# Another order of the steps in the mixing stage of a streaming encoder layer

**Trace summary.** One profiled execution on the slowest core, in us unless ns is written; L12 is line 12 of the kernel. 1 busy time (PEld: TensorE's weight loads), 2 busy tenths in 40 slices (PEclk: granted clock), 3 DMA queues, 4 the chain that ended last, 5 costly groups with the idle time before them and its releaser, 6 DMA issues.

```text
span 699.5 us, 8148 instructions; the slowest of 8 cores (693.2 to 699.5 us)
## 1 busy us (share of the span) xinstructions
PE 687.3 (98%) x3071; PEld 515.3 (74%) x3071; DVE 386.5 (55%) x575; ACT 266.7 (38%) x372; POOL 227.7 (33%) x100
## 2 busy tenths in 40 slices
PE   9999999999999999999999999999899999999996
PEld 5878888888888888888887866788677555566564
DVE  4668464645546461111122567848731877877896
ACT  4722223222222223222233535546123544655675
POOL 0135444443534444444334462542346000000000
PEclk9999999999999999999999999999699999999999
DMA  8633333333333233333333775533367999999993
GB/s 237 225 121 90 91 104 85 110 87 97 90 91 92 82 97 90 90 107 84 101 92 111 234 204 142 132 94 108 83 184 228 309 322 338 332 328 341 327 328 111
DMA packets 33911, 114.01 MB, mean 163 GB/s; under 512 B 4432, under 2 KB 5168, under 8 KB 33872
## 3 DMA queue, kind: packets, MB, share of 16 engines
q1 hardware_dynamic: 31936, 110.66, 52.1%
q10 hardware_dynamic: 1936, 2.82, 1.3%
HBM read 112.38 MB, written 1.18 MB: 162 GB/s over the span
## 4 chain that ended last, share of the span: by engine, by line
PE 89%; DMA 5%; DVE 3%; ACT 1%; issue 0%; ACTq 0%; DVEq 0%
PE bank L713 86%; DMA raw<-f 5%; PE norm_bank L713 1%; DVE lev L1665 1%; DVE wL L1323 1%; PE bank L816 1%; DVE lev L1664 1%; PE bank L966 1%; ACT lev L1238 0%; PE bank L959 0%; PE bank L1006 0%; ACT wH L1088 0%; PE bank L923 0%; PE bank L1035 0%; ACT fin_row L1187 0%
## 5 line engine op out<-in xcount | busy, mean ns | idle before, releaser
L707 POOL TENSOR_TENSOR wL<-raw,wH 128x1024 fp32r<-128x1024 f32 (+1 forms) x94 | 225.2, 2402 | 310.0 <-ACT wH L1088 310.0
L1088 ACT ACTIVATE wH<-raw 128x1024 fp32r<-128x1024 f32 (+1 forms) x161 | 167.0, 1045 | 193.2 <-PE bank L713 115.8
L713 PE MATMUL bank<-hH,wH 128*128 128x512 f32 (+2 forms) x360 | 141.6, 393 | 0.0
L713 PE MATMUL bank<-hL,wH 128*128 128x512 f32 (+2 forms) x360 | 140.7, 391 | 0.0
L713 PE MATMUL bank<-hH,wL 128*128 128x512 f32 (+1 forms) x352 | 137.6, 391 | 0.0
L1323 DVE TENSOR_TENSOR wL<-raw,wH 128x1024 fp32r<-128x1024 f32 x67 | 80.4, 1223 | 6.9 <-ACT wH L1088 5.7
L713 PE MATMUL bank<-wH,hO 128*96 128x512 f32 x236 | 82.8, 432 | 0.2
L713 PEld LDWEIGHTS bank<-hH,wH 128*128 128x128 f32 (+1 forms) x360 | 67.6, 188 | 16.4 <-issue 0.5
L713 PEld LDWEIGHTS bank<-hL,wH 128*128 128x128 f32 (+1 forms) x360 | 67.7, 188 | 16.4 <-issue 0.5
L713 PEld LDWEIGHTS bank<-hH,wL 128*128 128x128 f32 x352 | 66.4, 189 | 15.4
L713 PE MATMUL bank<-hidH,wH 128*128 128x512 f32 x176 | 69.8, 396 | 0.0
(11 more groups left out here) (275 smaller groups left out, 886.7 us busy)
## 6 DMA issues: line engine op xcount, KB each, us to landing
raw<-mix SPq DMA_DIRECT2D x74, 512.0 KB, 7.5
raw<-f SPq DMA_DIRECT2D x66, 512.0 KB, 19.1
raw<-f1i SPq DMA_DIRECT2D x38, 512.0 KB, 4.4
raw<-f1o SPq DMA_DIRECT2D x16, 448.0 KB, 3.9
raw<-f1o SPq DMA_DIRECT2D x8, 512.0 KB, 4.2
oraw<-open SPq DMA_DIRECT2D x7, 384.0 KB, 8.8
xT<-x SPq DMA_DIRECT2D x8, 256.0 KB, 8.7
tab<-table ACTq DMA_DIRECT2D x1, 674.5 KB, 6.7
```

The source lines that it names most:

```text
L707: pool.tensor_tensor(low[:, 0:n], raw[RAW_SLOT[u][0]][:, 0:n], high[:, 0:n].bitcast(F32), ALU.subtract).then_inc(s_low_pool, 1)
L713: return pe.matmul(out, lhsT, rhs, start=start, stop=stop, skip_group_check=True)
L1088: act.activation(wH[s][:, 0:n], raw[RAW_SLOT[u][0]][:, 0:n], ACT.Copy).then_inc(s_wH, 1)
```

**Old kernel.**

- time, median of 3 (lowest, highest): 701.48 us (699.66, 758.85)
- profiled execution: its time, its span: 701.32 us, 699.5 us (cores 693.2 to 699.5)
- TensorE busy: 687.3 us (98%)
- VectorE, ScalarE, GpSimd busy: 386.5, 266.7, 227.7 us
- chain that ended last: PE 89%, DMA 5%, DVE 3%, ACT 1%
- HBM read: 112.38 MB

**Reference program.**

```python
h = rmsnorm(x, norm_g)
gq, gk, gv, gr, glr, sq, sk, sv, gate_gla, gate_swa = in_projection(h, w_in)
q, k, v, la = gla_features(gq, gk, gv, glr, w_gate_up, b_gate)   # la: log decay, per token and channel
s_gla, o_gla = gla_block(state_gla, q, k, v, la)                 # linear attention with decay
# gla_block: b = cumsum(la); A[t,s] = sum_d q k exp(b_t - b_s), t >= s
#            o = A @ v + (q * exp(b)) @ S;  S_new = exp(b_L) * S + (k * exp(b_L - b))^T v
o_gla = rmsnorm(o_gla, gla_norm_g) * silu(gr)
o_swa, k_keep, v_keep = swa(sq, sk, sv, sinks)                   # window attention over 128 rows and the chunk
m = sigmoid(gate_gla) * (o_gla @ w_br_gla) + sigmoid(gate_swa) * (o_swa @ w_br_swa)
return x + m @ w_out
```

**Patch.** The list is written in another order; no step is added or taken away. In the stretch from the last third of GP to DG, the order was GP 2, MM 3, SC 5, PR 4, ME 3, GE, GX 0, GX 1, GR1.2, GR1.3, OT 3, EX 5, TH 0, AV 4, GV0.3, GX 2, PS 0, MM 4, ME 4, PR 5, GB0.0, GB0.1, DG. It is now MM 3, GP 2, GR1.1, ME 3, EX 4, AV 3, SC 5, GE, GR1.2, GX 0, GX 1, GV0.3, PS 0, PR 4, GR1.3, MM 4, GX 2, OT 3, EX 5, AV 4, TH 0, ME 4, GB0.0, GB0.1, GB0.2, PR 5, DG. OX 1 and MM 6 now stand ahead of GB1, the last attention step OT 5 behind GV1.3 and GA0.3, and the early steps (decay, transposes TX, first scores) are shuffled against the units SQ, GQ, GR.

```diff
--- before.py
+++ after.py
@@ -90,26 +90,26 @@
     def u(*names_and_steps):
         o.extend(("u", n) if isinstance(n, str) else n for n in names_and_steps)
 
-    u("GLR0", ("RS", 0), "SK0", "SV0", ("XI", 0), ("HO", 0), ("XI", 1), "GK0", ("LG", 0), "GK1", ("VK", 0),
-      ("SP", 0), ("KS", 0), "SQ0.0", "SQ0.1", ("LA", 0), "SQ0.2", "SQ0.3", "SQ1.0", ("LG", 1), ("QT", 0),
-      "SQ1.1", ("DE", 0), ("SP", 1), ("KD", 0), "GK2", "SQ1.2", ("LA", 1), ("LG", 2), ("DE", 1), ("SP", 2),
-      ("PT", 0), ("KD", 1), "SQ1.3", "GQ0.0", "GK3", ("LA", 2), ("TX", 0), ("QT", 1), ("LG", 3), ("TX", 1),
-      ("TX", 2), "GQ0.1", "GQ0.2", ("DE", 2), ("TX", 3), ("SP", 3), ("SC", 0), "GQ0.3", "GR0.0", ("SC", 1),
-      ("EX", 0), ("PT", 1), ("KD", 2), "GR0.1", ("PR", 0), ("GT", 0), ("LA", 3), "GR0.2", ("VO", 0), ("PT", 2),
-      ("TX", 4), ("EX", 1), ("DE", 3), ("MM", 0), ("AV", 0), ("TX", 5), ("SC", 2), ("ME", 0), ("PR", 1),
-      ("EX", 2), "GR0.3", ("OT", 0), ("SC", 3), "GV0.0", ("MM", 1), ("ME", 1), "GR1.0", ("AV", 1), ("TX", 6),
-      ("PR", 2), ("KD", 3), ("TX", 7), "GV0.1", ("EX", 3), ("OT", 1), ("AV", 2), ("PT", 3), ("MM", 2),
-      ("ME", 2), ("PR", 3), "GR1.1", ("SC", 4), ("OT", 2), ("GP", 0), ("GP", 1), "GV0.2", ("EX", 4), ("AV", 3),
-      ("GP", 2), ("MM", 3), ("SC", 5), ("PR", 4), ("ME", 3), ("GE", 0), ("GX", 0), ("GX", 1), "GR1.2", "GR1.3",
-      ("OT", 3), ("EX", 5), ("TH", 0), ("AV", 4), "GV0.3", ("GX", 2), ("PS", 0), ("MM", 4), ("ME", 4),
-      ("PR", 5), "GB0.0", "GB0.1", ("DG", 0), ("KT", 0), ("OT", 4), ("LV", 0), ("AV", 5), ("LV", 1), "GV1.0",
-      ("MM", 5), "GB0.2", ("OX", 0), "GB0.3", ("ME", 5), ("LV", 2), ("OQ", 0), ("LV", 3), "GV1.1", "GB1.0",
-      "GB1.1", ("OX", 1), ("MM", 6), ("ME", 6), ("OT", 5), "GB1.2", "GB1.3", "GV1.2", ("MM", 7), "GA0.0",
-      "GA0.1", ("ME", 7), "GV1.3", "GA0.2", ("PS", 1), ("GM", 0), ("OQ", 1), ("OH", 0), "GA0.3", "GA1.0",
-      "GA1.1", ("OX", 2), "GA1.2", "GA1.3", "BS0.0", ("OQ", 2), ("OX", 3), ("TH", 1), "BS0.1", "BS0.2",
-      ("OQ", 3), ("GN", 0), ("GO", 0), "BS0.3", "BS1.0", "BS1.1", ("OG", 0), "BS1.2", "BS1.3", ("OG", 1),
-      "BG0.0", "BG0.1", "BG0.2", ("TH", 2), "BG0.3", "BG1.0", "BG1.1", "BG1.2", ("MT", 0), "BG1.3", "WO0.0",
-      "WO0.1", "WO1.0", ("MT", 1), "WO1.1", "WO0.2", "WO0.3", "WO1.2", ("XT", 0), "WO1.3")
+    u("GLR0", ("RS", 0), "SK0", "SV0", ("XI", 0), ("HO", 0), ("XI", 1), "GK0", ("LG", 0), ("VK", 0), ("KS", 0),
+      "GK1", "SQ0.0", "SQ0.1", "SQ0.2", "SQ0.3", ("SP", 0), ("LA", 0), ("LG", 1), "SQ1.0", ("QT", 0), "SQ1.1",
+      ("DE", 0), ("SP", 1), ("KD", 0), "GK2", ("LA", 1), "SQ1.2", "SQ1.3", ("LG", 2), ("DE", 1), ("SP", 2),
+      "GQ0.0", ("PT", 0), ("KD", 1), "GK3", ("LA", 2), ("QT", 1), "GQ0.1", ("LG", 3), ("DE", 2), "GQ0.2",
+      ("TX", 0), ("SC", 0), "GQ0.3", ("SC", 1), ("SP", 3), ("PT", 1), ("TX", 1), ("TX", 2), ("TX", 3),
+      ("EX", 0), ("KD", 2), "GR0.0", "GR0.1", "GR0.2", ("PR", 0), ("LA", 3), ("MM", 0), ("GT", 0), ("EX", 1),
+      ("AV", 0), ("SC", 2), ("VO", 0), ("TX", 4), ("PR", 1), ("PT", 2), ("DE", 3), ("ME", 0), ("EX", 2),
+      "GR0.3", ("OT", 0), ("SC", 3), "GR1.0", "GV0.0", ("AV", 1), ("TX", 5), ("TX", 6), ("MM", 1), ("ME", 1),
+      ("PR", 2), ("TX", 7), "GV0.1", ("KD", 3), ("EX", 3), ("OT", 1), ("AV", 2), ("MM", 2), ("ME", 2),
+      ("PT", 3), ("PR", 3), "GV0.2", ("SC", 4), ("OT", 2), ("GP", 0), ("GP", 1), ("MM", 3), ("GP", 2), "GR1.1",
+      ("ME", 3), ("EX", 4), ("AV", 3), ("SC", 5), ("GE", 0), "GR1.2", ("GX", 0), ("GX", 1), "GV0.3", ("PS", 0),
+      ("PR", 4), "GR1.3", ("MM", 4), ("GX", 2), ("OT", 3), ("EX", 5), ("AV", 4), ("TH", 0), ("ME", 4), "GB0.0",
+      "GB0.1", "GB0.2", ("PR", 5), ("DG", 0), ("KT", 0), ("OT", 4), ("AV", 5), ("LV", 0), ("LV", 1), "GV1.0",
+      ("MM", 5), ("OX", 0), "GB0.3", ("ME", 5), ("LV", 2), "GV1.1", ("OQ", 0), ("LV", 3), ("OX", 1), ("MM", 6),
+      ("ME", 6), ("OQ", 1), "GB1.0", "GB1.1", "GB1.2", "GB1.3", "GV1.2", ("MM", 7), "GA0.0", ("GM", 0),
+      ("ME", 7), "GV1.3", ("PS", 1), "GA0.1", "GA0.2", "GA0.3", ("OT", 5), ("OH", 0), ("TH", 1), "GA1.0",
+      ("OX", 2), "GA1.1", ("OQ", 2), ("OX", 3), ("OQ", 3), ("GN", 0), "GA1.2", "GA1.3", "BS0.0", "BS0.1",
+      ("GO", 0), "BS0.2", "BS0.3", "BS1.0", ("OG", 0), ("TH", 2), "BS1.1", ("OG", 1), "BS1.2", "BS1.3",
+      "BG0.0", "BG0.1", "BG0.2", "BG0.3", "BG1.0", "BG1.1", ("MT", 0), "BG1.2", "BG1.3", "WO0.0", "WO0.1",
+      ("MT", 1), "WO1.0", "WO1.1", "WO0.2", "WO0.3", "WO1.2", ("XT", 0), "WO1.3")
     return o
```

**After the run.** Faster: a run takes 0.71% less time than it did.

The kernel after takes 696.01 us and the kernel before 701.48 us (medians of 5 executions each): 5.5 us less. The ratio is 0.9929, with a 95% interval of 0.9904 to 0.9955. The profiled execution took 694.86 us.

A forecast was written before the change was run, and what follows sets the result against it. TensorE was taken to bound the mixing stage. Removing 3.3 us of hole and 6.5 us of clock, 9.8 us in all, takes 701.5 to 691.7 us; a small rest makes it 692.5 us, range 688 to 702.

The forecast's parts named there:

- the old hole goes: Ahead of DG: some 8 us of TensorE work after GR1.3's eviction covers VectorE's 7 to 8 us, removing the 3.29 us wait.
- why VectorE was late: Level products ahead of DG: VectorE took about 7 us, single products costing 2.50 us beside a busy GpSimd, 0.35 beside idle.
- the clock is part of the price: Around and behind the hole ahead of DG: TensorE fell from 2.4 to 1.2 GHz after standing, losing 6.9 us of clock.
- a hole of under 1 us and mostly no fall of the clock: Ahead of DG in the new order: what was expected to remain of the 3.29 us hole and its lost clock.
- the way to a slower kernel: GX 2 ahead of OT 3 and AV 4 opens a new hole, old one stays: 711 us; slower by over 2%: 0.04.
- 6.5 us of clock: Clock lost around and behind the hole ahead of DG, not counting some 0.4 us inside it; added to the hole's 3.3 us.
- the last stage moves along: Late stretches with full DMA start when the mixing stage frees the weight buffers, so they move with it; no size given.

**Why the prediction was right in the main and too large in size.**

The forecast was 692.5 us, with a gain of 9 us; the measured time is 696.01 us, a gain of 5.5 us (ratio 0.9929, interval 0.9904 to 0.9955, or 5.0 us by the ratio), inside the stated range of 688 to 702 us.

**The main cause.** Before, TensorE stood for 3.3 us ahead of the gate-level products (DG), because VectorE was late with the last level product, and then ran for 3.4 to 13.7 us at half its clock, depending on the core. The new order takes this hole away and puts one of 1.6 us in its place. Two runs show that the cause lies in this stretch of 40 list entries: alone in the old kernel it gave the ratio 0.9935, and with it alone put back in the new kernel the ratio was 0.9994 (0.9975 to 1.0012). The other moves, early and late, brought the last OX step 4.5 us forward and moved the end of the mixing stage by 0.4 us in the mean of the cores (584.0 us without them, 583.6 us with them).

**Right: the old hole goes.** The argument was that about 8 us of TensorE's work now stand between the eviction of GR1.3 and DG, enough for the 7 to 8 us of VectorE. DG starts 4 us after the levels are done on core 3 (496.38 against 492.34 us) and 2.4 us after them on core 0, which kept its clock. TensorE's listed work was rather 9.5 us (core 0, 484.02 to 495.05 us, less the hole of 1.6 us). And the last third of the levels no longer meets GpSimd: with the products that follow it, it took from 489.56 to 492.34 us, 2.8 us, where it had taken 7. The prediction had not argued this; that part of the margin is luck.

**Right: why VectorE was late.** Single level products took 2.50 to 2.57 us beside a busy GpSimd and 0.35 us beside an idle one. With three of GpSimd's low parts cut from 1024 to 8 columns, in the old order, all took 0.35 us, the hole vanished and the kernel took 695.36 us, ratio 0.9881. This is what the Trainium skill states on the page "SBUF — State Buffer", section "SBUF: two separate sides": VectorE and GpSimd arbitrate for one pair of ports, and an operation of VectorE with two inputs in SBUF waits for the whole of a GpSimd instruction that reads SBUF. By that rule each long product should end as GpSimd's instruction does, and the trace agrees: GpSimd's pair ended at 486.16 us, the second long product of the kernel after at 486.37 us. That GpSimd's reading of SBUF is what counts, and not something else in its instruction, no run here separates.

**Right: the clock is part of the price.** Filling the old hole with twelve useless matmuls let DG start no earlier, kept the clock at 1.00 and saved 4.1 us (ratio 0.9942, interval 0.992 to 0.9964, or 2.5 to 5.6 us). The Trainium skill, page "TensorE: Matmul & The Clock Gate", section "Part 1: The HAM clock gate (the "warmup" mystery)", tells of two levels, 1.2 GHz for an idle engine and 2.4 GHz for a busy one; the trace agrees on the lower level, with 0.50 in every row of 2 us between 498 and 506 us on the six cores that stayed low. It differs on the way back: in those rows the engine was busy for 2.00 of 2.00 us and stayed at 0.50.

**The step that failed: "a hole of under 1 us and mostly no fall of the clock".** The hole ahead of DG went to nothing, but a new one of 1.6 us opened ahead of AV 4 on every core, and on cores 2 and 3 it took 1.7 us of clock as well. A hole ahead of AV 4 had been named, but as the way to a slower kernel and with another culprit, the last third of the levels. It is the second third that does it: moved ahead of the copy PR 4 on VectorE, it now holds the two long products, and PR 4 is late. With PR 4, the copy that AV 4 reads, alone moved ahead of the level products, the new kernel's ratio to the kernel before went from 0.9913 to 0.9879 on one chip, and AV 4 no longer waited. By the ratios this is 2.4 us.

**The term that was mis-sized: 6.5 us of clock.** It was read from the windows of the slowest core and taken for the kernel. From the start of DG to the first OX step, three of the eight cores took 17.1 to 17.3 us, three 16.4 us and two 12.7 to 12.8 us; with the hole filled all took 11.6 to 11.7 us. So the clock cost 5.6 us on the slowest core, less than the 6.5 us counted, and 4.2 us in the mean of the eight, close to the 4.1 us that filling the hole gave the kernel. The whole price of the old hole is then 3.3 + 4.2 = 7.5 us rather than 9.8, and a second run comes near: with GpSimd's low parts made short, the marker at the end of the mixing stage moved by 7.9 us in the mean and the time by 8.4 us (interval 6.9 to 9.9 us). Together the two misses come out near the gain: 9.8, less 2.3 for clock priced too high, less 2.4 for the new hole, is 5.1 us, against 5.0 to 5.5 measured.

Whether the time follows the mean of the cores or the latest one, these runs do not separate. With the change, the hole filled, GpSimd made short and PR 4 moved, the marker's mean moved by 5.3, 3.8, 7.9 and 7.3 us, that of its latest core by 5.9, 4.0, 8.8 and 8.2 us, and the times fell by 5.0 to 5.5, 4.1, 8.4 and 8.5 us.

**Right: the last stage moves along.** It took 108.2 us before and 108.1 us after in the mean of the cores, although its DMA is full. The reason given, that its loads start as the mixing stage frees the buffers, fits this but was not tested by itself.

**What to carry to other kernels.**

In a kernel with one fixed order for all engines, look at each engine's queue behind a slow step, not only at the step that TensorE waits for: moving a group of operations earlier also moves it ahead of a small copy that something else needs. Price a hole on TensorE by its length and by the lost clock behind it, and read the lost clock on every core. Where operations of VectorE with both inputs in SBUF differ sevenfold in length, look at what GpSimd does in those microseconds before reordering anything.

**What the runs showed of the hardware that was not expected.**

- A hole of 1.6 us was enough for the clock to fall to half on some cores, and holes of equal length left it alone on others: two of eight cores in the profiled execution of the kernel after, four of eight in the one on another chip, four of eight with the stretch alone in the old kernel. Each time it came back after 3.4 us.
- After the hole of 3.3 us, in the same program, cores 1 and 7 were at half clock for 3.4 us, cores 4, 5 and 6 for 10.2 us and cores 0, 2 and 3 for 13.7 us, although the engine was busy again for 10.00 of 10.00 us at 0.62. With the old stretch put back in the new kernel it was 3.4 us on five cores and 13.7 us on three. In both profiles the cores that came back soon were those whose hole ended latest, by fractions of a microsecond: DG started at 495.35 us on them and at 495.02 us or earlier on the others in the kernel before, at 495.53 us or later and at 495.22 or earlier in the other kernel. Why is not shown.
- Work of no use on TensorE, put where it would have stood, made the kernel 4.1 us faster.
